# q of differential attention stored once, scores of the two maps as 64-row matmuls

## The edit

q is stored once, in QT of shape 128 by 2 by 2048 (the two heads), in place of QZ of 128 by 2 by 2 by 2048. The fill with zeros ahead of each pair's projections is gone, and the last add of a q unit is one instruction over 128 partitions instead of two over 64. Each score matmul takes 64 partitions of K and of q: map 0 the lower, map 1 the upper.

```diff
-    QZ = view(O_Y, BF16, [2, 2, S])
+    QT = view(O_Y, BF16, [2, S])
...
-                for p0, p1, dst in dsts[hl]:
-                    last = dve.tensor_tensor(out=dst[:, tok(g)], in0=T1b[b][p0:p1, :], in1=SQb[b][p0:p1, :],
-                                             op=ALU.add)
-                last.then_inc(ZQK.sem, ZQK.up(u))
+                dve.tensor_tensor(out=dsts[hl][:, tok(g)], in0=T1b[b], in1=SQb[b], op=ALU.add).then_inc(
+                    ZQK.sem, ZQK.up(u))
...
         for m in range(2):
-            mm = pe.matmul(ps(b * 2 + m, 0, 256), lhsT=KT[:, hl, kt * 128:(kt + 1) * 128],
-                           rhs=QZ[:, hl, m, qg * 256:(qg + 1) * 256],
-                           start=True, stop=True)
+            mm = pe.matmul(ps(b * 2 + m, 0, 256), lhsT=KT[m * 64:(m + 1) * 64, hl, kt * 128:(kt + 1) * 128],
+                           rhs=QT[m * 64:(m + 1) * 64, hl, qg * 256:(qg + 1) * 256], start=True, stop=True)
         mm.then_inc(SMM.sem, SMM.up((pr, hl, qg, kt)))
...
-    def dve_da_sets(dve, pr, what):
-        if what == 'qz':
-            if pr:
-                dve.wait_ge(PVM.sem, PVM.at((0, 1, 7, NT - 1)))
-            dve.memset(QZ, 0.0).then_inc(MSD.sem, MSD.up(('qz', pr)))
-            dve.wait_ge(MSD.sem, MSD.at(('qz', pr)))
-        else:
-            dve.memset(VA[:, :, :, 128:130], 1.0).then_inc(MSD.sem, MSD.up(('va', pr)))
-
-    QDST = [[(0, 64, QZ[0:64, hl, 0, :]), (64, 128, QZ[64:128, hl, 1, :])] for hl in range(2)]
-    KDST = [[(0, 128, KT[:, hl, :])] for hl in range(2)]
+    def dve_da_ones(dve, pr):
+        dve.memset(VA[:, :, :, 128:130], 1.0).then_inc(MSD.sem, MSD.up(('va', pr)))
...
             for pr in range(2):
-                dve_da_sets(dve, pr, 'qz')
-                dve_qk(dve, ('q', pr), True, 0, QDST)
-                dve_qk(dve, ('k', pr), True, 1, KDST)
-                dve_da_sets(dve, pr, 'va')
+                dve_qk(dve, ('q', pr), True, 0, [QT[:, hl, :] for hl in range(2)])
+                dve_qk(dve, ('k', pr), True, 1, [KT[:, hl, :] for hl in range(2)])
+                dve_da_ones(dve, pr)
                 dve_tokens(dve, ('v', pr))
                 dve_da(dve, pr)
```

More of the change, by code:

```diff
@@ L1387, in _ @@
             for pr in range(2):
-                dve_qk(dve, ('rq', pr), False, 0, [[(0, 128, RQT)]])
-                dve_qk(dve, ('rk', pr), False, 0, [[(0, 128, RKT)]])
+                dve_qk(dve, ('rq', pr), False, 0, [RQT])
+                dve_qk(dve, ('rk', pr), False, 0, [RKT])
                 dve_tokens(dve, ('rv', pr))
```

## The program it belongs to

```python
DA_HEADS, DA_HEAD_DIM, SEQ = 4, 64, 2048
qa = rope_half(rmsnorm(qa.reshape(b, s, DA_HEADS * 2, DA_HEAD_DIM), da_q_gain), positions)
ka = rope_half(rmsnorm(ka.reshape(b, s, DA_HEADS * 2, DA_HEAD_DIM), da_k_gain), positions)
qa = qa.reshape(b, s, DA_HEADS, 2, DA_HEAD_DIM).transpose(0, 2, 3, 1, 4)
ka = ka.reshape(b, s, DA_HEADS, 2, DA_HEAD_DIM).transpose(0, 2, 3, 1, 4)
...
sc = jnp.einsum('bhmqd,bhmkd->bhmqk', qblk, k).astype(jnp.float32) * scale
p = jax.nn.softmax(sc, axis=-1)
w = p[:, :, 0] - lam * p[:, :, 1]
return jnp.einsum('bhqk,bhkv->bhqv', w.astype(v.dtype), v)
```

## Baseline

| what | value |
|---|---|
| time, median of 3 runs | 2795.66 us (2795.28 to 2878.2) |
| the profiled execution: time | 2793.04 us |
| its span, slowest of 8 cores | 2791.4 us (2778.4 to 2791.4) |
| PE (TensorE matmul) busy | 2080.8 us (75%) |
| PEld (weight load) busy | 1029.5 us (37%) |
| DVE (VectorE) busy | 1045.3 us (37%) |
| ACT (ScalarE) busy | 855.6 us (31%) |
| L923, matmuls with V | 2048 of 244 ns, 230.8 us busy |
| L905, scores of attention | 1024 of 312 ns, 229.9 us busy |
| L969, exp of attention | 512 of 596 ns, 293.7 us busy |
| L1082, scores of retention | 512 of 390 ns, 100.5 us busy |

### Its profile

One profiled execution on the slowest core, in us unless ns is written; L12 is line 12 of the kernel. 1 busy time (PEld: TensorE's weight loads), 2 busy tenths in 40 slices (PEclk: granted clock), 3 DMA queues, 4 the chain that ended last, 5 costly groups with the idle time before them and its releaser, 6 DMA issues.

```text
span 2791.4 us, 35671 instructions; the slowest of 8 cores (2778.4 to 2791.4 us)
## 1 busy us (share of the span) xinstructions
PE 2080.8 (75%) x11297; PEld 1029.5 (37%) x11416; DVE 1045.3 (37%) x1967; ACT 855.6 (31%) x1811; POOL 145.3 (5%) x236
## 2 busy tenths in 40 slices
PE   1999999912576655657666377677779997999999
PEld 1344444400133333114333153343334442444444
DVE  3444433126321111431111557756763444222111
ACT  2321211152226666225666322222122205212110
POOL 0010000140000000000000000000000000000000
PEclk9999999955678888568888685585559998999999
DMA  9676775210000000000000020001002214447444
GB/s 238 168 152 145 165 147 114 44 15 23 8 16 1 1 1 1 0 4 13 1 1 1 16 33 1 1 18 24 1 1 35 42 23 76 76 82 136 77 72 102
DMA packets 50849, 144.65 MB, mean 52 GB/s; under 512 B 10608, under 2 KB 13296, under 8 KB 50416
## 3 DMA queue, kind: packets, MB, share of 16 engines
q0 software_dynamic: 32960, 83.96, 19.2%
q1 hardware_dynamic: 16560, 54.21, 5.9%
q10 hardware_dynamic: 1152, 4.19, 0.6%
HBM read 217.91 MB, written 8.39 MB: 81 GB/s over the span
## 4 chain that ended last, share of the span: by engine, by line
PE 68%; ACT 12%; DVE 9%; issue 7%; DMA 1%; POOL 1%; SPq 1%; ACTq 1%; DVEq 0%; another core or an unknown queue 0%; POOLq 0%
PE pp L543 11%; PE pp L518 10%; PE pp L522 10%; PE pp L923 5%; PE pp L1118 5%; ACT arena L969 5%; PE pp L786 4%; PE pp L905 3%; PE pp L865 3%; PE pp L1082 3%; PE pp L1258 2%; PE pp L1262 2%; PE pp L1277 2%; PE pp L791 2%; PE pp L1254 1%
## 5 line engine op out<-in xcount | busy, mean ns | idle before, releaser
L923 PE MATMUL pp<-arena 128*128 128x129 bf16 x2048 | 230.8, 244 | 218.1 <-ACT arena L969 211.6
L518 PE MATMUL pp<-arena 128*128 128x512 bf16 x1378 | 336.0, 382 | 13.8 <-ACT arena L460 9.6
L522 PE MATMUL pp<-arena 128*128 128x512 bf16 x1380 | 333.1, 382 | 1.6 <-issue 0.2
L969 ACT ACTIVATE arena<-pp 128x512 bf16<-128x512 f32 x512 | 293.7, 596 | 116.0 <-PE pp L905 109.3
L543 PE MATMUL pp<-arena 128*128 128x512 bf16 x1379 | 303.5, 379 | 1.6
L601 DVE TENSOR_TENSOR arena<-arena,pp 128x512 bf16<-128x512 f32 x176 | 120.8, 687 | 421.3 <-PE pp L522 404.1
L923 PEld LDWEIGHTS pp<-arena 128*128 128x128 bf16 x2048 | 145.5, 106 | 338.2 <-issue 323.3
L570 ACT ACTIVATE arena<-pp 128x512 f32<-128x512 f32 x176 | 104.7, 597 | 471.6 <-PE pp L518 465.9
L1118 PE MATMUL pp<-arena 128*128 128x128 bf16 x1024 | 174.2, 294 | 94.4 <-DVE arena L1098 61.1
L905 PE MATMUL pp<-arena 128*128 128x256 bf16 x1024 | 229.9, 312 | 0.0
L1098 DVE SCALAR_TENSOR_TENSOR arena<-pp,arena 128x256 bf16<-128x256 f32 x448 | 194.5, 479 | 35.9 <-PE pp L1082 34.3
(11 more groups left out here) (141 smaller groups left out, 2025.3 us busy)
## 6 DMA issues: line engine op xcount, KB each, us to landing
arena<-w_ada SPq DMA_DIRECT2D x72, 512.0 KB, 9.2
arena<-f1w POOLq DMA_DIRECT2D x44, 512.0 KB, 11.0
arena<-f2w POOLq DMA_DIRECT2D x44, 512.0 KB, 8.8
outT<-arena SPq DMA_DIRECT2D x16, 512.0 KB, 7.0
arena<-f1w POOLq DMA_DIRECT2D x16, 384.0 KB, 13.6
arena<-f2w POOLq DMA_DIRECT2D x16, 384.0 KB, 12.5
arena<-f1w POOLq DMA_DIRECT2D x16, 320.0 KB, 16.0
arena<-w_in POOLq DMA_DIRECT2D x10, 512.0 KB, 5.3
```

What stands on the lines that cost most here:

```text
L518: mm = pe.matmul(ps(2 * q), lhsT=W1s[j % 3][:, k, fl * 128:(fl + 1) * 128], rhs=HTG[:, k, half * 512:(half + 1) * 512], start=(k == 0), st ...
L522: mm = pe.matmul(ps(2 * q + 1), lhsT=W3s[j % 3][:, k, fl * 128:(fl + 1) * 128], rhs=HTG[:, k, half * 512:(half + 1) * 512], start=(k == 0) ...
L923: mm = pe.matmul(ps(4 + qt, m * 130, m * 130 + 129), lhsT=PT[:, b, m, qt * 128:(qt + 1) * 128], rhs=VA[:, kt, hl, 0:129], start=(kt == 0 a ...
L969: act.activation(out=PT[:, b, :, :], in_=sview, func=AF.Exp, scale=0.125).then_inc(EXP.sem, EXP.up((pr, hl, qg, kt)))
```

## Expected

TensorE was taken to set attention's pace at the half clock, the loop exp, V matmuls, scores, exp at the full clock. +32 us for clock and 4 us back for the fill gave +28, 2824 us; predicted 2822, between 2766 and 2848.

## Measured

Change in run time: +1.6%.

| what | before | changed |
|---|---|---|
| time | 2795.28 and 2795.66 us | 2843.07 and 2840.00 us |
| ratio of these, 95% interval | | 1.0165 (1.0121 to 1.0209) |
| slowest core's span in the profile | 2791.4 us | 2841.2 us |
| mean clock of that core | 0.825 | 0.757 |

The change made the kernel 1.65% slower, 46 us of 2795.66 (34 to 58 by the interval). Left out are three executions in which the cores of one die or of both ran at a lower clock than in the others: 2878.2 us of the kernel before, 2949.21 and 2962.13 us of the changed one.

The account below looks back on a forecast made before the run.

Parts of the forecast that it names:

- the clock would stay low: TensorE in attention: half-filled scores fail to raise the clock, as in retention at 0.50; attention, averaging 0.83, stays mostly low.
- the pair brings little: Score matmuls on two row halves: no gain per step at the half clock, as V matmuls behind them spread out.
- the 32 us: Attention's 512 steps: 293 would go from 0.75 to 0.86 us as the full clock is lost, +32 us.
- the fill with zeros is worth 4 us: Fill at the second pair of heads, 6.90 us on the chain: 4 us back, as projection and norm run beside it.
- The rival: Attention: pair overlaps and clock still rises, 0.05 us saved per step, some 26 us, about 2766 us; no separate chance given.

## Looking back

### Why the prediction was right in kind and short in size

**The main cause.** The change made the kernel 1.65% slower (1.0165, 1.0121 to 1.0209; 46 us) because 64-row score matmuls hardly ever raise TensorE's clock again after the gap between groups of queries. TensorE is idle for about 5 us in that gap and the clock falls to 0.50 (1.2 GHz) in both kernels. A group has 16 steps of two score matmuls, one exp and four matmuls with V, and 240 groups lie behind a gap (30 on each of 8 cores). Before, the clock rose again in all 240, after 3 to 7 steps; after, in 8 of them. Attention ran at a mean clock of 0.83 before and at 0.50 after, and a group of 256 queries takes 19.84 us instead of 18.20. With the store of the change kept and only the scores put back on all 128 rows, the clock rose in 240 of 240 groups and the kernel took 0.9977 of the time before. That it is the rows was shown with an added matmul of 256 columns per step: over 128 rows the clock rose in all 240 groups (mean 0.83) and the kernel took 2831.68 us; over 64 rows, with the same columns and the same 1.09 us per step at the half clock, it rose in none (0.50) and the kernel took 2925.66 us. The Trainium skill, page "TensorE: Matmul & The Clock Gate", section "What's actually happening", says of this gate that "activity releases the throttle"; the trace agrees, and the two runs add that the rows in use count as part of the activity.

**Right: the clock would stay low.** The prediction read this from retention, whose scores are 64-row pairs and which stood at 0.50 while TensorE was busy 46.64 of 60 us. Busy time was no guide, the mean clock of the stretch was. That inference carried the forecast. It rested on one comparison of two stages that differ in more than their scores, so it was a guess until the runs with the added matmul bore it out.

**Right: the pair brings little, but for a reason the prediction lacked.** It said that the V matmuls "spread out" behind a pair. With both scores put on the same half of the rows a pair held TensorE for 0.54 us, in the changed kernel for 0.33 us: the pair overlaps and saves 0.21 us at the half clock. Against that stand two stalls of 0.11 to 0.12 us, one each time the work changes between 64 and 128 rows. They cancel, nearly, at the half clock. At the full clock the overlap saves 0.11 us (256 columns at 2.4 GHz) and the stalls cost about twice that: the changed kernel's first group has 0.32 us from the V matmuls to the pair, of which 0.215 are columns, and 0.23 from the pair to the V matmuls, of which 0.107 are (the second is an upper bound, as these matmuls also wait for exp). The loop through exp hides the loss: two steps took 1.50 us with either form. One full-row matmul of 256 columns in place of the pair, with no change of row mode, took 1.39 us for two. The Trainium skill, page "TensorEngine Tiling (Array Packing)", section "Key Properties", says that changing the tiling mode drains TensorE; the trace agrees in that it shows a stall at each change, about 0.11 us each way. Ahead of the pair it also shows the weight load, 0.10 us long and hidden under the V matmuls before, starting only with the pair.

**Mis-sized: the 32 us.** The term was 293 steps going from 0.75 to 0.86 us. Both factors were off.
- Price of a step. The 0.86 us of a half-clock step before was one of two kinds, 0.86 and 1.05 by turns. Over all groups behind a gap, transposes included, a step takes 0.77 us at the full clock; at the half clock it took 0.95 before and takes 0.93 after. A step that loses the full clock costs 0.16 us, not 0.11. A step that was at the half clock already gains 0.02, where the prediction took nothing.
- Number of steps. All the time at the half clock was counted as steps, but part of it lies in the gaps, where the clock falls before the next group begins. Counted in the trace, on the slowest core, 151 of the 512 steps before were at the half clock (144 to 152 on the others), so 361 were at the full one and not 293. Of these the 32 steps of the first group of each pair of heads keep the full clock in both kernels. The other 329 are 11.0 of 16 in each of 30 groups.

With these a group loses 11.0 * 0.16 - 5.0 * 0.02 = 1.66 us; measured were 1.64 in the first pair of heads and 1.74 in the second. Over the 30 groups that is 50 us, less 3 for the fill: 47, against 46 measured and 28 forecast. Both errors of the term went the same way, so the forecast was short; the measured time still lies within the stated range, which went to 2848 us.

**Right, about: the fill with zeros is worth 4 us.** It took 6.9 us on VectorE each time, but the projection and the norm ran beside most of it: 1.3 us came back at the first pair of heads and 2.0 at the second (1.0 on the other seven cores), 3.3 together. With only the store, the fill and the add changed and the scores on all rows the kernel took 6 us less (3 to 10).

**The rival.** It was that the pair truly overlaps and the clock still rises, saving 26 us. The first half was so. The saving would not have come: with full rows in the first 8 key tiles of each group and half rows in the other 8 the clock was up (0.80 in the mean), the half-row steps ran at the full clock, and the group took 18.19 us, as before the change.

### What to carry to other kernels

A 64-row pair on the two halves of the array overlaps, but between 128-row matmuls it pays two stalls of about 0.11 us; with 256 columns that eats the gain at the half clock and exceeds it at the full one. Look at what the clock does before trimming rows that hold zeros: if it has to rise again after each gap, the "wasted" rows may be what raises it, and they do so with zeros in them. A shorter gap, in which the clock doesn't fall, was not tried here. Price a change of clock by the mean of several steps, as a loop with two buffers can alternate between a short and a long one, and count the time in gaps apart.

### What the runs showed of the hardware

- TensorE's busy time doesn't tell the clock. It was busy 50.46 of 60 us at 0.50 (both 64-row scores on the same half) and 34.21 of 60 at 0.83 (one full-row score matmul).
- The granted clock depends on the rows in use, not on columns alone: 0.83 against 0.50 with an added matmul of 256 columns over 128 or over 64 rows; the clock rose in 240 and in 0 of 240 groups.
- It is not all or nothing. With 64-row pairs among full-row V matmuls the clock still rose in 8 of 240 groups.
- Rows of zeros count as rows. With half of the rows of the moving q zero (the kernel before) and with none (the changed kernel, its scores put back on all rows) the clock rose in 240 of 240 groups, a group took 18.20 and 18.19 us and the mean clock was 0.825 in both.
- Raising and holding differ. The changed kernel kept the full clock through all 16 steps of its first group, which followed the dense projection of v, lost it in the gap, and on the slowest core had 0.50 from there on to the end of that attention. Half rows behind eight full-row steps held it too (two steps in 1.50 us).
- The change between 64-row and 128-row work costs 0.11 to 0.12 us each way at the half clock, and about the same at the full one (from the V matmuls to the pair 0.32 us, of which 0.215 are columns; behind the pair at most 0.12). A weight load of 0.10 us, hidden before, lies open at the change ahead of the pair.
- Added useless work, a full-row matmul of 256 columns in each step that nobody reads, made the changed kernel faster, 2831.68 against 2840.00 and 2843.07 us, by giving back the clock.
- Why full rows raise the clock, by the filled part of the array or by something that goes with it, such as current, wasn't separated. The comparison of zeros with data leaves the weights (K) as they are, so it is no test of current.
